# The preparation stage of a bidirectional RWKV-7 layer: v projected before the norm, low-rank maps in the bank of r

## The chip, the cores and the metric

The kernel runs on one core of a Trainium2 chip, as one launch. The time is device time in microseconds (us); the figure for a kernel is the median of its runs. The core has TensorE (PE, matrix multiply, writing to eight PSUM banks of 128 partitions by 512 float32), ScalarE (ACT, functions such as sigmoid and exponential), VectorE (DVE), GpSimd (POOL, elementwise work here) and SyncE (SP, which here issues all loads and stores of this stage). The engines run side by side and wait for one another only through semaphores.

## What is computed

One layer over 512 latent tokens and 256 context tokens of width 1024: a normalisation, one input projection that feeds a pooling mixer and a bidirectional RWKV-7 mixer with 16 heads of 64, a merge, and a mixture of 32 experts. The change lies in what is computed from the projections of r, k and v before the recurrence. Of the reference:

```python
def short_conv(u, w): ...          # 3 taps along the tokens, per channel
kk = heads(k * k_k)
kk = kk / jnp.maximum(jnp.linalg.norm(kk, axis=-1, keepdims=True), 1e-12)
for d in range(N_DIR):
    w_log = -jax.nn.softplus(-(w0[d] + jnp.tanh(xw[:, :, d]) @ w2[d])) - DECAY_OFFSET
    decay = jnp.exp(-jnp.exp(w_log))
    a = jax.nn.sigmoid(a0[d] + xa[:, :, d] @ a2[d])
    k_d = heads(k * (1.0 + (a - 1.0) * k_a))
    y, s_fin = rwkv7_scan(init_states[d], r_h, heads(decay), k_d, v_h, kk, kk * heads(a), reverse=(d == 1))
    bonus = (jnp.sum(r_h * k_d * r_k, axis=-1, keepdims=True) * v_h).reshape(b, t, D_RWKV)
```

Everything is float32.

## The kernel before

The kernel is a row of stages, with a barrier of all engines between them: `begin` and `low_rank_inputs` (normalised tokens `hT`, low-rank inputs `xw`, `xa`), `prepare` (this change), `recurrence`, `read_out`, `merge`, `project_out`, `route`, `experts`. The order of the work is written out by hand, engine by engine; there is no scheduler.

`prepare` makes one round for each of the eight blocks of 128 channels (`m`; two rounds, `u` = 0 and 1, in each pass of a hardware loop). The 768 tokens are split into 512 latent and 256 context ones. A round of PE is: the projection of k (`project("k")`, eight matmuls over the latent tokens, eight over the context ones), two low-rank maps for `a` (`low("a")`, one for each direction), the projection of r (latent alone), the sums of squares of k over each head (`norm`, a matmul with the mask `heads`), two low-rank maps for `w`, the projection of v, and a matmul that sums r*k over each head (`bonus`). A float32 matmul shows in the trace as two entries. ACT takes each result out of PSUM: `tap` copies a projection times the middle tap of the convolution, `sig` is the sigmoid of a low-rank map (two ACT instructions for each direction). It then squares (`ksq`), raises the norm to the power -1/2 by Ln and Exp (`rnorm`), and takes the exponentials of the summed decays (`exp0`, `exp1`). DVE adds the outer taps of the convolutions straight from PSUM (`conv_k`, `conv_r`, `conv_v`), scales k (`kraw`), guards the norm, sums the decays by a scan for each direction (`cum0`, `cum1`), multiplies r into k (`kds`), and builds the operands of the recurrence, `KR` and `BK`, for direction 0 (`dec0`) and 1 (`dec1`). POOL computes `kd0` and `kd1` from k and the sigmoids of `a`.

`Order` holds, for each engine, the list of results that a round posts; another engine waits for one of them by name, `value(name, m)` for this round and `value(name, m, 1)` for the round before. The eight banks are given out by hand: before, r has bank 0, k banks 1 and (context) 3, v banks 2 and the other half of 3, the low-rank maps banks 5, 6 for one direction and 4, 7 for the other, the norm reuses k's, the bonus bank 7. SP stores v and the operands to DRAM and loads the weights two rounds ahead (`w`, two buffers). After the eighth round PE projects the pooling mixer's input for three tiles of tokens (L434), with weights `w_pool`; their last part is loaded over a buffer that POOL reads until `kd1` of the eighth round (L371).

Of the kernel before, what the change touches and what calls it, by code (L numbers as in the profile page):

```python
# [15 lines left out]
ALU = mybir.AluOpType  # L16
ACT = mybir.ActivationFunctionType
AX = mybir.AxisListType
ds = bass.ds
# [3 lines left out]
KT = D // P  # L23
SEQ, CTX = 512, 256
TOK = CTX + SEQ
HD = 64
C = 64
# [259 lines left out]
def prepare(nc, g, I, w, par, wload):  # L287


    with ExitStack() as ctx:  # L290
        sb = lambda n, s, d=F32: ctx.enter_context(nc.sbuf_tensor(n, s, d))
        sem = lambda n: ctx.enter_context(nc.semaphore(n))
        rk = sb("pr_rk", [P, P])
        r, k, v = sb("pr_r", [P, TOK]), sb("pr_k", [P, TOK]), sb("pr_v", [P, TOK])
        kraw, ksq, kk = sb("pr_kraw", [P, TOK]), sb("pr_ksq", [P, TOK]), sb("pr_kk", [P, TOK])
        norm = sb("pr_norm", [P, TOK])
# [18 lines left out]
        INPUT = (B_K, B_R, B_V)  # L315
# [19 lines left out]
        with nc.Block() as block:  # L335
            @block.sync
            def _(sp):
# [10 lines left out]
                def store_operands(m, mt2, d):  # L348
                    sp.wait_ge(dve_s, dve_o.value(f"dec{d}", m))
                    for dst, src in ((g["kr_dram"], KR), (g["bk_dram"], BK)):  # L350
                        sp.dma_start(dst[d].rearrange("c p m n -> p c (m n)")[:, :, ds(mt2, 2 * C)],
                                     src[:, d, :, :, :].rearrange("p c b t -> p c (b t)")).then_inc(stored[d], 16)

                with sp.Fori(0, KT // 2 - 1) as i:
                    for u in range(2):
# [4 lines left out]
                        store_operands(m, mt2, 0)  # L360
# [5 lines left out]
                        store_operands(m, mt2, 1)  # L366
# [13 lines left out]
            def _(pe):  # L380
                pe_o.start(pe)
                with pe.Fori(0, KT // 2) as i:
                    for u in range(2):
# [4 lines left out]
                        def project(name):  # L388
# [3 lines left out]

                            if name == "k":
                                pe.wait_ge(dve_s, dve_o.value("conv_v", m, 1))
                            elif name == "v":
                                pe.wait_ge(dve_s, dve_o.value("guard", m))
# [15 lines left out]
                        pe.wait_ge(dve_s, dve_o.value("guard", m, 1))  # L412
# [15 lines left out]

                pe.wait_ge(g["wp_loaded"], 32)
                for t in range(3):  # L430
                    if t == 2:
                        pe.wait_ge(dve_s, dve_o.value("conv_v", KT - 1))
# [5 lines left out]
            def _(act):  # L438
                act_o.start(act)
                with act.Fori(0, KT // 2) as i:  # L440
                    for u in range(2):
# [28 lines left out]
                        sig("a1")  # L470
                        act.wait_ge(dve_s, dve_o.value("kraw", m))
                        act_o.done("ksq", act.activation(ksq[:, :], kraw[:, :], ACT.Square))
                        tap("r", "dec1")
                        sig("w0")
                        sig("w1")
                        act.wait_ge(dve_s, dve_o.value("guard", m))
                        act.activation(norm[:, :], norm[:, :], ACT.Ln)
                        act.drain()
                        act_o.done("rnorm", act.activation(norm[:, :], norm[:, :], ACT.Exp, scale=-0.5))
# [4 lines left out]
                        tap("v", "bonus")  # L484
# [21 lines left out]
            def _(dve):  # L506
# [10 lines left out]
                with dve.Fori(0, KT // 2) as i:  # L517
                    for u in range(2):
# [6 lines left out]
                        def conv(name):  # L525
                            _j, y, b, bc, q = mixed[name]
                            dve.wait_ge(act_s, act_o.value(f"tap_{name}", m))
# [9 lines left out]

                        conv("k")
                        dve.drain()
                        dve.tensor_scalar(k_ka[:, :], k[:, :], pr(P_KA), None, ALU.mult)  # L540
                        dve.tensor_scalar(k_rest[:, :], k[:, :], one_less[:, 0:1], None, ALU.mult)
                        dve.tensor_scalar(rk[:, :], heads, pr(P_RK), None, ALU.mult)
                        dve_o.done("kraw", dve.tensor_scalar(kraw[:, :], k[:, :], pr(P_KK), None, ALU.mult))  # L543
                        conv("r")
                        dve.wait_ge(pe_s, pe_o.value("norm", m))
                        for part, (a, n) in enumerate(parts):
                            last = dve.tensor_scalar(norm[:, a:a + n], NORM[part][:, 0:n], 1e-24, None, ALU.max)
                        dve_o.done("guard", last)
# [5 lines left out]
                        dve.wait_ge(pool_s, pool_o.value("kd1", m))  # L554
# [1536 lines left out]
```

## Time and profile before

| | us |
|---|---|
| median of 3 runs | 1564.72 |
| lowest to highest | 1561.89 to 1565.51 |
| the profiled execution | 1565.51 |
| span of that execution, first to last instruction | 1563.5 |
| mean granted TensorE clock | 0.939 of full |
| PE busy | 1338.7 (86%) |
| DVE busy | 634.8 (41%) |
| ACT busy | 561.8 (36%) |
| POOL busy | 234.9 (15%) |

The time of an execution lies about 2 us above its span. A profile's times start at the first instruction. The eight rounds of `prepare` run from 83 to 349 us, the three pooling tiles until 370, and the recurrence begins at 371. An entry of the timeline gives the start, the length, the engine, the line of the kernel, and in brackets how long the engine was idle before it and what ended that. Matmul entries overlap a little, so a step's length on PE is read from the start of one group to the start of the next. In the lists of order below, `waits pr_act` means a wait for a result that ACT posts, `pr_dve`, `pr_pe`, `pr_pool` likewise.

### The profile page before, as it was taken

The numbers are of one execution on the slowest core, as the hardware profiler recorded it, in microseconds if no ns is written. First come the engines' busy times: TensorE is split into PE (matmuls) and PEld (weight loads), VectorE is DVE, ScalarE is ACT, GpSimd is POOL, SyncE is SP. The second block draws the span as 40 slices with busy tenths as digits, with TensorE's granted clock in tenths as the row PEclk, the third lists the DMA queues.
The fourth block names the chain that finished last, engine by engine and source line by source line (L and its number), as shares of the span: only waits on it lengthen the run. The fifth ranks groups of instructions, "written<-read, shape, count | busy, mean of one in ns | idle before, by whom it ended". The sixth has DMA issues, their size and how long they took to land. (4 is left out here: it accounts for less than half of the span.)

```text
span 1563.5 us, 37612 instructions
## 1 busy us (share of the span) xinstructions
PE 1338.7 (86%) x16458; PEld 804.1 (51%) x16458; DVE 634.8 (41%) x982; ACT 561.8 (36%) x859; POOL 234.9 (15%) x191
## 2 busy tenths in 40 slices
PE   5889999999999999999997669899999559777780
PEld 2445555555888888888884224344434323222220
DVE  1357777773455544455442350533413330000004
ACT  4244454542655655565552560000002101111113
POOL 0011123112122433333310000000000011010002
PEclk9999999999999999999998889999999669998995
DMA  8205665546221222222205009644446369999985
GB/s 369 88 1 160 176 186 151 168 117 190 101 71 71 71 77 78 77 78 78 78 11 231 5 0 369 255 147 156 155 169 266 156 259 399 423 427 424 424 351 188
DMA packets 102761, 281.42 MB, mean 180 GB/s; under 512 B 18627, under 2 KB 67907, under 8 KB 88531
## 3 DMA queue, kind: packets, MB, share of 16 engines
q1 hardware_dynamic: 96660, 249.81, 43.0%
q0 software_dynamic: 5952, 29.36, 4.8%
q8 instruction: 126, 2.06, 0.5%
q14 instruction: 23, 0.19, 0.0%
HBM read 234.05 MB, written 53.49 MB: 184 GB/s over the span
## 5 line engine op out<-in xcount | busy, mean ns | idle before, releaser
L391 PE MATMUL pr_ps<-hT,pr_w 128*128 128x512 f32 x384 | 172.2, 602 | 4.0 <-DVEq L99 4.0
L972 DVE COPY_PREDICATED rc_T<-masks_sb,rc_ps 128x512 f32<-128x512 uint32 x96 | 65.2, 729 | 151.3 <-PE rc_ps L761 151.3
L391 PEld LDWEIGHTS pr_ps<-hT,pr_w 128*128 128x128 f32 x384 | 72.1, 191 | 94.9 <-issue 90.1
L1200 PE MATMUL mg_ps<-hT,mg_w 128*128 128x512 f32 x256 | 113.6, 602 | 3.2 <-PEq L1021 3.2
L1662 DVE TENSOR_TENSOR mg_w<-mg_w,ex_pgu 128x256 f32<-128x256 f32 x16 | 6.7, 422 | 192.4 <-ACT mg_w L1656 192.4
L1200 PEld LDWEIGHTS mg_ps<-hT,mg_w 128*128 128x128 f32 x256 | 49.5, 194 | 66.8 <-issue 66.8
L761 PE MATMUL rc_ps<-rc_T,rc_Z 64*64 64x64 f32 x3840 | 74.1, 221 | 6.8 <-issue 5.3
L1219 ACT ACTIVATE mg_sig<-mg_ps 128x512 f32<-128x512 f32 x16 | 9.6, 597 | 188.5 <-PE mg_ps L1200 188.5
L912 ACT ACTIVATE rc_G<-rc_ps 128x512 f32<-128x512 f32 x120 | 66.4, 599 | 24.0 <-PE rc_ps L761 23.3
L734 PE MATMUL rc_ps<-masks_sb,rc_T 128*128 128x128 f32 x480 | 67.6, 281 | 5.1 <-DVE rc_Tf L970 4.7
L761 PEld LDWEIGHTS rc_ps<-rc_T,rc_Z 64*64 64x64 f32 x3840 | 64.7, 134 | 13.3 <-issue 8.0
L501 POOL TENSOR_TENSOR pr_kd<-pr_rate,pool_space 128x768 f32<-128x768 f32 x16 | 29.0, 1812 | 279.5 <-DVE pr_kraw L543 279.5
L936 POOL TENSOR_TENSOR rc_Z<-rc_Z,masks_sb 64x512 f32<-64x512 f32 x48 | 64.4, 1341 | 42.6 <-ACT rc_Z L894 40.0
L914 ACT ACTIVATE rc_Tt<-rc_ps 128x512 f32<-128x512 f32 x120 | 66.8, 609 | 5.6 <-PE rc_ps L734 5.5
L894 ACT ACTIVATE rc_Z<-rc_ps 128x1024 f32<-128x1024 f32 (+1 forms) x48 | 41.5, 881 | 75.5 <-PE rc_ps L727 75.5
L1656 ACT ACTIVATE mg_w<-ex_pgu 128x256 f32<-128x256 f32 x16 | 6.1, 384 | 160.5 <-PE ex_pgu L1794 160.5
L761 PE MATMUL rc_ps<-rc_G,rc_Tt 64*64 64x64 f32 x3072 | 56.9, 221 | 3.9 <-issue 2.2
L1306 PE MATMUL po_ps<-pl_w_box,merged 128*128 128x512 f32 x128 | 57.3, 608 | 2.8 <-PEq L1155 2.8
L399 PE MATMUL pr_ps<-hT,pr_w 128*128 128x256 f32 x256 | 57.9, 379 | 0.0
L1200 PE MATMUL mg_ps<-rwkv_y,mg_w 128*128 128x512 f32 x128 | 57.6, 603 | 0.0
L734 PEld LDWEIGHTS rc_ps<-masks_sb,rc_T 128*128 128x128 f32 x480 | 51.2, 141 | 11.4 <-DVE rc_Tf L970 6.5
L761 PEld LDWEIGHTS rc_ps<-rc_G,rc_Tt 64*64 64x64 f32 x3072 | 50.3, 134 | 10.7 <-issue 5.3
(352 smaller groups left out, 2608.4 us busy)
## 6 DMA issues: line engine op xcount, KB each, us to landing
bonus_sb<-in_ada_w SPq DMA_DIRECT2D x16, 1024.0 KB, 7.0
mg_w<-in_w_merge SPq DMA_DIRECT2D x8, 1792.0 KB, 7.4
pr_w<-in_w_prep SPq DMA_DIRECT2D x8, 1664.0 KB, 9.7
kr_chunks<-pr_KR SPq DMA_DIRECT2D x16, 768.0 KB, 4.2
bk_chunks<-pr_BK SPq DMA_DIRECT2D x16, 768.0 KB, 6.5
rc_BK<-bk_chunks SPq DMA_DIRECT2D x24, 512.0 KB, 4.2
rc_KR<-kr_chunks SPq DMA_DIRECT2D x24, 512.0 KB, 4.3
rwkv_y<-in_w_experts SPq DMA_DIRECT2D x5, 2048.0 KB, 17.7
```

Of the source, the lines that this page charges most:

```text
L391: last = pe.matmul(lat_bank[:, :], wv[:, j * KT + kt, :], hT[:, kt, lat], start=(kt == 0), stop=(kt == KT - 1))
L399: last = pe.matmul(ctx_bank[:, 0:CTX], wv[:, j * KT + kt, :], hT[:, kt, 0:CTX], start=(kt == 0), stop=(kt == KT - 1))
L501: pool.tensor_tensor(kd[:, d, :], rate[:, d, :], k_ka[:, :], ALU.mult)
L734: last = pe.transpose(out[:, q // Q, q % Q * P:q % Q * P + P], src(q), g["ident"])
L761: last = pe.matmul(out[to, k, q * C:q * C + C], lhs(at, q, s, b), rhs(at, q, s, b), start=True, stop=True)
L894: act.activation(Z[u][:, d // 2, :, at:at + Q, 0:w], src.rearrange("p b (j n) -> p b j n", n=P)[:, :, :, 0:w], ACT.Copy).then_inc(act_s, 1)
L912: act.activation(G[:, d, :, :, :], src[:, :, 0:Q * C].rearrange("p s (q t) -> p s q t", q=Q), ACT.Copy).then_inc(act_s, 1)
L914: act.activation(Tt[:, d, :, :, :], turned, ACT.Copy).then_inc(act_s, 1)
L936: pool.tensor_tensor(first, first, both[OWN[side], 0:C].unsqueeze(1).unsqueeze(1).to_broadcast([HD, 2, Q, C]), ALU.mult)
L972: dve.copy_predicated(T[u][:, d, :, :, :].rearrange("p q b t -> p b q t"), level(int(s[1:]), d), by_side).then_inc(dve_s, 1)
L1200: last = pe.matmul(ps[u][j][:, :], w[:, u, w0 + k, :], rhs, start=(k == 0), stop=(k == n - 1))
L1306: last = pe.matmul(ps[t % 2][:, h * 512:h * 512 + 512], merged[:, k, t * P:t * P + P], w[:, k, h * 512:h * 512 + 512], start=(k == 0), sto ...
```

## The change

Within `prepare` four things change.

- **Banks.** The low-rank maps' second pair is banks 0 and 7 instead of 4 and 7, so direction 0 of `a` and direction 1 of `w` write r's bank. The context part of k moves to bank 3 and that of v to bank 4, whole banks. The norm goes to banks 5 and 6, which the `w` maps of direction 0 have just used.
- **PE's order.** Before: k, a, r, norm, w, v, bonus. Now: k, a, r, v, w, norm, bonus. PE waits for `sig_a0` ahead of r and for `sig_w0` ahead of the norm. Its waits inside the projections of k and v are gone.
- **ACT, DVE.** ACT now does r's and v's copies early and the norm's power between the exponentials of direction 0 and those of direction 1. DVE does `kds` and `conv_v` ahead of the scans, guard and bonus behind them, instead of `conv_v` and bonus between `dec0` and `dec1`.
- **SP.** v is stored first, then the next weights are loaded, then both operand pairs are stored. In the last round the load of the last part of `w_pool` stands behind the store of v. PE waits for `conv_v` of the last round ahead of all three pooling tiles.

```diff
-        B_R, B_K, B_V = bank[0:3]
-        B_KC, B_VC = bank[3][:, 0:CTX], bank[3][:, CTX:2 * CTX]
-        PAIR = [(bank[5], bank[6]), (bank[4], bank[7])]
-        NORM = (B_K, B_KC)
+        B_R, B_K, B_V, B_KC, B_VC = bank[0:5]
+        PAIR = [(bank[5], bank[6]), (B_R, bank[7])]
...
-        pe_o = Order(pe_s, ["k", "a0", "a1", "r", "norm", "w0", "w1", "v", "bonus"])
-        act_o = Order(act_s, ["tap_k", "sig_a0", "sig_a1", "ksq", "tap_r", "sig_w0", "sig_w1", "rnorm", "exp0", "exp1", "tap_v"])
-        dve_o = Order(dve_s, ["conv_k", "kraw", "conv_r", "guard", "cum0", "cum1", "kds", "kk", "dec0", "conv_v", "bonus", "dec1"])
+        pe_o = Order(pe_s, ["k", "a0", "a1", "r", "v", "w0", "w1", "norm", "bonus"])
+        act_o = Order(act_s, ["tap_k", "sig_a0", "sig_a1", "tap_r", "ksq", "tap_v", "sig_w0", "sig_w1", "exp0", "rnorm", "exp1"])
+        dve_o = Order(dve_s, ["conv_k", "kraw", "conv_r", "kds", "conv_v", "cum0", "cum1", "guard", "bonus", "kk", "dec0", "dec1"])
...
                 for m in (KT - 2, KT - 1):
+                    store(m, m * C)
                     if m == KT - 1:
                         sp.wait_ge(pool_s, pool_o.value("kd1", m))
                         sp.dma_start(g["w_pool"][:, 0:LATE_K, :], I["w_pool"][:, 0:LATE_K, :]).then_inc(g["wp_loaded"], 16)
-                    store_operands(m, m * 2 * C, 0)
-                    store(m, m * C)
-                    store_operands(m, m * 2 * C, 1)
+                    store_operands(m, m * 2 * C)
...
-                        pe.wait_ge(dve_s, dve_o.value("guard", m, 1))
+                        pe.wait_ge(dve_s, dve_o.value("conv_k", m, 1))
                         project("k")
                         pe.wait_ge(dve_s, dve_o.value("bonus", m, 1))
                         pe.wait_ge(act_s, act_o.value("sig_w1", m, 1))
                         low("a")
+                        pe.wait_ge(act_s, act_o.value("sig_a0", m))
                         project("r")
-                        pe.wait_ge(act_s, act_o.value("ksq", m))
+                        pe.wait_ge(dve_s, dve_o.value("conv_v", m, 1))
+                        project("v")
+                        pe.wait_ge(act_s, act_o.value("sig_a1", m))
+                        pe.wait_ge(dve_s, dve_o.value("conv_r", m))
+                        low("w")
+                        pe.wait_ge(act_s, act_o.value("sig_w0", m))
                         for part, (a, n) in enumerate(parts):
-                            last = pe.matmul(NORM[part][:, 0:n], heads, ksq[:, a:a + n], start=True, stop=True)
+                            last = pe.matmul(PAIR[0][part][:, 0:n], heads, ksq[:, a:a + n], start=True, stop=True)
                         pe_o.done("norm", last)
-                        low("w")
-                        project("v")
...
+                            if d == 0:
+                                act.wait_ge(dve_s, dve_o.value("guard", m))
+                                act.activation(norm[:, :], norm[:, :], ACT.Ln)
+                                act.drain()
+                                act_o.done("rnorm", act.activation(norm[:, :], norm[:, :], ACT.Exp, scale=-0.5))
```

How the instructions stand on the engines; `pr_ps0` to `pr_ps7` are the banks.

PE in the first round, from the `a` maps into the projection of r, before:

```order
L408 MATMUL pr_ps4<-xa_sb,pr_w 128x512 [waits pr_act]
L408 MATMUL pr_ps5<-xa_sb,pr_w 128x512
L408 MATMUL pr_ps7<-xa_sb,pr_w 128x256
L408 MATMUL pr_ps6<-xa_sb,pr_w 128x256
L391 MATMUL pr_ps0<-hT,pr_w 128x512 x8
L418 REGISTER_ALU
```

and now:

```order
L400 MATMUL pr_ps0<-xa_sb,pr_w 128x512 [waits pr_act]
L400 MATMUL pr_ps5<-xa_sb,pr_w 128x512
L400 MATMUL pr_ps7<-xa_sb,pr_w 128x256
L400 MATMUL pr_ps6<-xa_sb,pr_w 128x256
L409 REGISTER_ALU
L388 MATMUL pr_ps0<-hT,pr_w 128x512 [waits pr_act]
L388 MATMUL pr_ps0<-hT,pr_w 128x512 x7
```

The bank that the first `a` map fills is the one that r is projected into, and r's first matmul has a wait for ACT.

PE in the same round behind the projection of v, now:

```order
L400 MATMUL pr_ps5<-xw_sb,pr_w 128x512 [waits pr_dve]
L400 MATMUL pr_ps0<-xw_sb,pr_w 128x512
L400 MATMUL pr_ps6<-xw_sb,pr_w 128x256
L400 MATMUL pr_ps7<-xw_sb,pr_w 128x256
L416 REGISTER_ALU
L418 MATMUL pr_ps5<-pr_ksq,masks_sb 128x512 [waits pr_act]
L418 MATMUL pr_ps6<-pr_ksq,masks_sb 128x256
L420 REGISTER_ALU
L421 REGISTER_ALU [waits pr_act]
```

The `w` maps and the norm, which stood ahead of v, stand behind it, and the norm's bank 5 is that of the first `w` map, with a wait for ACT.

ACT in the same round from the sigmoids of `w` on, before:

```order
L464 ACTIVATE pr_s<-pr_ps4,pr_par 128x512 [waits pr_pe]
L464 ACTIVATE pr_s<-pr_ps7,pr_par 128x256
L476 REGISTER_ALU
L477 ACT_TABLE_LOAD
L477 ACTIVATE pr_norm<-pr_norm 128x768 [waits pr_dve]
L479 ACT_TABLE_LOAD
L479 ACTIVATE pr_norm<-pr_norm 128x768
L481 REGISTER_ALU
L482 ACTIVATE pr_e0<-pr_cum 128x768 [waits pr_dve]
L483 ACTIVATE pr_e1<-pr_cum 128x768
```

and now:

```order
L459 ACTIVATE pr_s<-pr_ps0,pr_par 128x512 [waits pr_pe]
L459 ACTIVATE pr_s<-pr_ps7,pr_par 128x256
L473 REGISTER_ALU
L474 ACT_TABLE_LOAD
L474 ACTIVATE pr_e0<-pr_cum 128x768 [waits pr_dve]
L475 ACTIVATE pr_e1<-pr_cum 128x768
L477 REGISTER_ALU
L478 ACT_TABLE_LOAD
L478 ACTIVATE pr_norm<-pr_norm 128x768 [waits pr_dve]
L480 ACT_TABLE_LOAD
L480 ACTIVATE pr_norm<-pr_norm 128x768
```

A table load stands ahead of the first exponential as well as ahead of the logarithm and of the power, three behind the sigmoids where there were two.

SP in the last round (the stores of `v`, `KR` and `BK` and the load of `w_pool`), before:

```order
L371 DMA pool_space<-in_w_pool 128x1536 [waits pr_pool]
L351 DMA kr_chunks<-pr_KR 128x12x128 [waits pr_dve]
L351 DMA bk_chunks<-pr_BK 128x12x128
L345 DMA v_chunks<-pr_v 128x12x64 [waits pr_dve]
L351 DMA kr_chunks<-pr_KR 128x12x128 [waits pr_dve]
L351 DMA bk_chunks<-pr_BK 128x12x128
```

and now:

```order
L343 DMA v_chunks<-pr_v 128x12x64 [waits pr_dve]
L370 DMA pool_space<-in_w_pool 128x1536 [waits pr_pool]
L350 DMA kr_chunks<-pr_KR 128x12x128 [waits pr_dve]
L350 DMA bk_chunks<-pr_BK 128x12x128
L350 DMA kr_chunks<-pr_KR 128x12x128 [waits pr_dve]
L350 DMA bk_chunks<-pr_BK 128x12x128
```

The load of `w_pool` moved behind the store of v.

## Rows read from the trace of the kernel before

**Rows 1.** Page, slices: the granted TensorE clock, in tenths.
```profile
PEclk9999999999999999999998889999999669998995
```

**Rows 2.** Windows, us: busy time by engine, instructions, granted clock, DMA share, GB/s.
```profile
95.50:128.50 33.00, 33.00 (x105) 17.52 (x104) 24.53 (x37) 16.10 (x23) 7.19 (x4) 1.00 0.27 67
...
293.70:326.70 33.00, 33.00 (x105) 17.52 (x104) 24.53 (x37) 16.10 (x23) 7.20 (x4) 1.00 0.64 197
```

**Rows 3.** Timeline, PE, last round: start us, length us, line, tiles, count.
```profile
316.26 7.03 PE L391 MATMUL pr_ps<-hT,pr_w 128*128 128x512 f32 x16
...
326.67 1.56 PE L408 MATMUL pr_ps<-xa_sb,pr_w 64*128 64x512 f32 x8
...
328.16 7.13 PE L391 MATMUL pr_ps<-hT,pr_w 128*128 128x512 f32 x16
...
335.13 1.45 PE L420 MATMUL pr_ps<-pr_ksq,masks_sb 128*128 128x512 f32 x4
...
336.51 1.56 PE L408 MATMUL pr_ps<-xw_sb,pr_w 64*128 64x512 f32 x8
...
338.00 7.13 PE L391 MATMUL pr_ps<-hT,pr_w 128*128 128x512 f32 x16
...
348.43 1.02 PE L426 MATMUL pr_ps<-pr_rkd,pr_rk 128*128 128x512 f32 x2
...
349.29 20.76 PE L434 MATMUL pr_ps<-pool_space,hT 128*128 128x512 f32 x48
```

**Rows 4.** Timeline, ACT, last round.
```profile
326.78 0.69 ACT L453 ACTIVATE pr_k<-pr_ps,pr_par 128x512 f32<-128x512 f32 x1 [10.12 <-PE pr_ps L399]
...
327.85 1.28 ACT L464 ACT_TABLE_LOAD   x1
...
329.14 2.00 ACT L464 ACTIVATE pr_rate<-pr_ps,pr_par 128x512 f32<-128x512 f32 x4
...
338.11 2.00 ACT L464 ACTIVATE pr_s<-pr_ps,pr_par 128x512 f32<-128x512 f32 x4 [2.09 <-PE pr_ps L408]
...
341.41 0.84 ACT L477 ACTIVATE pr_norm<-pr_norm 128x768 f32<-128x768 f32 x1
...
344.35 0.83 ACT L482 ACTIVATE pr_e<-pr_cum 128x768 f32<-128x768 f32 x1
```

**Rows 5.** Timeline, DVE and POOL, last round.
```profile
327.86 2.35 DVE L533 SCALAR_TENSOR_TENSOR pr_k<-pr_ps,pr_par,pr_k 128x511 f32<-128x511 f32 x4 [2.98 <-ACT pr_k L455]
...
337.54 1.01 DVE L547 TENSOR_SCALAR pr_norm<-pr_ps 128x512 f32<-128x512 f32 x2
...
338.04 1.81 POOL L503 TENSOR_TENSOR pr_kd<-pr_kd,pool_space 128x768 f32<-128x768 f32 x1
...
339.19 3.92 DVE L553 TENSOR_TENSOR_SCAN pr_cum<-pr_reset,pr_s 128x768 f32<-128x768 f32 x2 [0.64 <-ACT pr_s L464]
...
343.04 0.66 DVE L555 TENSOR_TENSOR pr_rkd<-pr_kd 128x512 f32<-128x512 f32 x1
...
344.48 0.96 DVE L559 TENSOR_TENSOR pr_kk<-pr_kraw,pr_norm 128x768 f32<-128x768 f32 x1
...
345.54 0.96 DVE L566 SCALAR_TENSOR_TENSOR pr_bb<-pr_kk,pr_rate 128x768 f32<-128x768 f32 x1
...
349.07 0.95 DVE L575 TENSOR_TENSOR pr_BK<-pr_kd,pr_e 128x768 f32<-128x768 f32 x1
```

**Rows 6.** Timeline of the v store; DMA issues 280 to 380: KB, us to landing.
```profile
352.32 1.83 SPq L345 DMA_DIRECT2D v_chunks<-pr_v  x1
...
v_chunks<-pr_v SPq DMA_DIRECT2D x3, 384.0 KB, 6.5
...
pool_space<-in_w_pool SPq DMA_DIRECT2D x1, 768.0 KB, 4.3
```

**Rows 7.** Timeline, PE, after idle times elsewhere, which the brackets give.
```profile
83.24 8.82 PE L391 MATMUL pr_ps<-hT,pr_w 128*128 128x512 f32 x16 [3.99 <-DVEq L99]
...
924.98 1.13 PE L1066 MATMUL ro_var<-mg_w,mean_w 128*128 128x512 f32 x2 [2.56 <-ACT mg_w L1091]
```

More of the change, by code:

```diff
@@ L346, in store, with store_operands @@
                                  v[:, :].rearrange("p (c t) -> p c t", t=C)).then_inc(vstored, 16)
[L348 to L352, printed above, removed]
+                def store_operands(m, mt2):
+                    for d in range(2):
+                        sp.wait_ge(dve_s, dve_o.value(f"dec{d}", m))
+                        for dst, src in ((g["kr_dram"], KR), (g["bk_dram"], BK)):
+                            sp.dma_start(dst[d].rearrange("c p m n -> p c (m n)")[:, :, ds(mt2, 2 * C)],
+                                         src[:, d, :, :, :].rearrange("p c b t -> p c (b t)")).then_inc(stored[d], 16)
                 with sp.Fori(0, KT // 2 - 1) as i:
@@ L359, in _ @@
                         nxt_p = sp.snap(i * 2 * P * NPAR + (u + 2) * P * NPAR)
-                        store_operands(m, mt2, 0)
                         store(m, mt)
@@ L470, in _ @@
                         sig("a1")
+                        tap("r", "dec1")
                         act.wait_ge(dve_s, dve_o.value("kraw", m))
                         act_o.done("ksq", act.activation(ksq[:, :], kraw[:, :], ACT.Square))
-                        tap("r", "dec1")
+                        tap("v", "bonus")
                         sig("w0")
                         sig("w1")
[L476 to L479, printed above, removed]
                         for d in range(2):
@@ L524, in _ @@
                         dve.tensor_scalar(one_less[:, :], pr(P_KA), -1.0, 1.0, ALU.mult, ALU.add)
-                        def conv(name):
+                        for name in ("k", "r", "v"):
                             _j, y, b, bc, q = mixed[name]
+                            if name == "v":
+                                dve.wait_ge(pool_s, pool_o.value("kd1", m))
+                                dve.tensor_tensor(rkd[:, :], kd[:, 0, lat], kd[:, 1, lat], ALU.add)
+                                dve.drain()
+                                dve_o.done("kds", dve.tensor_tensor(rkd[:, :], rkd[:, :], r[:, lat], ALU.mult))
                             dve.wait_ge(act_s, act_o.value(f"tap_{name}", m))
@@ L536, in conv @@
                             dve_o.done(f"conv_{name}", last)
[L538 to L548, printed above, removed]
+                            if name == "k":
+                                dve.drain()
+                                dve.tensor_scalar(k_ka[:, :], k[:, :], pr(P_KA), None, ALU.mult)
+                                dve.tensor_scalar(k_rest[:, :], k[:, :], one_less[:, 0:1], None, ALU.mult)
+                                dve.tensor_scalar(rk[:, :], heads, pr(P_RK), None, ALU.mult)
+                                dve_o.done("kraw", dve.tensor_scalar(kraw[:, :], k[:, :], pr(P_KK), None, ALU.mult))
                         for d in range(2):
@@ L553, in _ @@
                             dve_o.done(f"cum{d}", dve.tensor_tensor_scan(cum[:, d, f], rs[:, f], s_dec[:, d, f], 0.0, ALU.mult, ALU.add))
-                        dve.wait_ge(pool_s, pool_o.value("kd1", m))
-                        dve.tensor_tensor(rkd[:, :], kd[:, 0, lat], kd[:, 1, lat], ALU.add)
                         dve.drain()
-                        dve_o.done("kds", dve.tensor_tensor(rkd[:, :], rkd[:, :], r[:, lat], ALU.mult))
+                        dve.wait_ge(pe_s, pe_o.value("norm", m))
+                        for part, (a, n) in enumerate(parts):
+                            last = dve.tensor_scalar(norm[:, a:a + n], PAIR[0][part][:, 0:n], 1e-24, None, ALU.max)
+                        dve_o.done("guard", last)
+                        dve.wait_ge(pe_s, pe_o.value("bonus", m))
+                        dve_o.done("bonus", dve.tensor_tensor(g["bonus"][:, ds(mreg, 1), :], B_BONUS[:, :].unsqueeze(1), v[:, lat].unsqueeze(1), ALU.mult))
                         dve.wait_ge(act_s, act_o.value("rnorm", m))
@@ L575, in _ @@
                             dve_o.done(f"dec{d}", dve.tensor_tensor(BK[:, d, :, u, :], chunks(kd[:, d, :]), chunks(e_out[:, :]), ALU.mult))
-                            if d == 0:
-                                conv("v")
-                                dve.drain()
-                                dve.wait_ge(pe_s, pe_o.value("bonus", m))
-                                dve_o.done("bonus", dve.tensor_tensor(g["bonus"][:, ds(mreg, 1), :], B_BONUS[:, :].unsqueeze(1), v[:, lat].unsqueeze(1), ALU.mult))
 def recurrence_units():
```

12 lines of the change are left out of this document (3 added, 9 removed).

## The prediction

> **What bounds the kernel now.** Only the preparation stage is changed, so I looked there alone, first for the engine without gaps. The windows show PE busy for 33.00 of 33.00 us in a round, DVE for 24.5, ACT for 16 to 17, POOL for 7.2, with the clock granted in full; the first and the last of seven such windows stand in [rows 2], and the other five read the same. The DMA share there is about a half, and no PE wait for a load appears. PE is the bound, and whatever makes it wait lengthens the stage one for one. The next stages begin behind a barrier, so a later end of this stage moves all of them.
>
> PE's round is the difference of starts in [rows 3]: k 10.41 (326.67 - 316.26), the two `a` maps 1.49, r 6.97, the norm 1.38, the `w` maps 1.49, v 10.43 (348.43 - 338.00), bonus 0.86. The sum is 33.03. The changed round has the same matmuls, so these lengths stay, in another order: k, a, r, v, w, norm, bonus. What may be added are waits. I therefore followed each new wait to the instruction that posts it.
>
> **The wait ahead of r.** Before, r had a bank of its own and started as the `a` maps ended. Now it needs the first sigmoid of `a`, since that empties r's bank. ACT starts to copy k at 326.78, 0.11 behind the end of k's issue on PE, loads a table at 327.85 and starts the sigmoids at 329.14 [rows 4]. There are four in 2.00 us, two for each direction, a long one and a short one; the first two end about 1.05 in (as k's copies, of the same sizes, take 1.07 up to the table load). The first sigmoid is thus posted at 330.19, and PE resumes about 0.08 later, which is an estimate from the 0.03 to 0.11 by which engines follow one another here (326.78 behind 326.67; 327.86 on DVE behind the end of k's copies, [rows 5]). In the profile before, r starts at 328.16. The wait is 330.27 - 328.16 = 2.11 us a round. ACT's chain k copy, table, sigmoid can't start sooner, since the copy waits for the whole of k. Bounds: without the table load it would be 0.8; with the clock fallen behind it (below) 3.9.
>
> The row shows that the sigmoids begin 1.29 us behind the start of the table load, so the switch costs 1.28 and nothing behind it [rows 4]. The Trainium skill, "ScalarE: Activation LUTs", section "What ACT_TABLE_LOAD costs", puts a switch at 1283 ns and a drain of some 1380 ns more. By that rule the wait would be 3.49 and eight rounds would cost 11 us more; by the trace they don't. I take the trace.
>
> **The wait ahead of the norm.** The norm now writes the bank of the first `w` map, and waits for its sigmoid. Before, ACT started that sigmoid at 338.11, 0.11 behind the end of the maps' issue at 338.00 [rows 3, 4]. ACT is free by then also in the new order: v's copies end 0.11 + 1.07 = 1.18 behind the end of v, the maps 1.49 + 0.11 = 1.60 behind it, and no table is loaded between (both sides are copies and sigmoids, as in the lists of order). The sigmoid is posted 1.05 later and PE resumes at 0.11 + 1.05 + 0.08 = 1.24 behind the `w` maps. That is 1.24 us a round. Bounds: 0 if the sigmoid were out of the way, 2.2 if both directions' sigmoids had to pass first.
>
> Bonus needs the second sigmoid (0.11 + 2.00 = 2.11 behind the maps); the norm ends at 1.24 + 1.38 = 2.62, so it covers this. The waits of v, of the `w` maps and of k are for results that DVE posts 10 us or more ahead, as the next part shows.
>
> Eight rounds: 8 x (2.11 + 1.24) = 26.8 us. The new round is 36.4.
>
> **Whether DVE keeps up.** In the old order DVE had an idle 2.98 ahead of k's convolution [rows 5]; the new order strings everything from v on behind one another. Counted from the end of v's issue (zero): v's copies end at 1.2; its convolution 2.35, as k's, to 3.5; two scans of 4.0 to 7.5; guard 1.0 to 8.6; Ln, table and Exp up to `kk`, 344.48 - 341.41 = 3.07, to 11.6 (the new table load and direction 0's two exponentials of 0.83, [rows 4], fit between the first scan at 5.5 and the guard: 5.5 + 1.6 + 1.28 = 8.4); `kk` to the first operand step 1.06, to 12.7; each direction 350.02 - 345.54 = 4.48, to 21.7. Then k's convolution of the next round up to POOL's last result, 339.85 - 327.86 = 12.0, to 33.9; `kds` 344.48 - 343.04 = 1.44, to 35.3 [rows 5]. Only then may v's next convolution start, which by PE's clock is at 36.4 + 1.2 = 37.6. So this ring closes in 34.1 us against PE's 36.4: 2.3 us a round are to spare. It also says that the stage wouldn't get back to 33.03 even without the two waits. The bonus result that frees bank 7 comes at about 9.3, wanted at 15.4; `conv_v` at 3.5, wanted 20 us later; `conv_r` at about 29, wanted at 36.4. The stores and the weights' load have their old round or more to land, at a DMA share of about a half [rows 2], so I cost them at nothing.
>
> **The end of the stage.** Before, the last part of `w_pool` was issued at POOL's last result, about 9 us ahead of PE's need at 349.29. Now it stands on SP behind the store of v. That store waits for `conv_v`, 3.5 behind the end of v, and occupies SP's queue for 1.83 [rows 6]. The load then takes 4.3 to land: 3.5 + 1.8 + 4.3 = 9.6. PE is through with bonus at 1.49 + 1.24 + 1.38 + 0.86 = 4.97, so the three pooling tiles start 4.7 us late. Bounds: if the store takes the queue for a moment only, 3.2; if the load waits until the store has landed (6.5), 9.3. From the other side the store of direction 1's operands, issued at 21.7 and landing about 6.5 later (as v's), at 28.2, replaces the end of the tiles at 4.97 + 20.76 = 25.7 if the load were immediate, so no less than 2.5 is lost. Behind an idle 3.99 us the first sixteen entries took 8.82 instead of 7.03 [rows 7, 3], the half clock for a while: 1.8 us more. Together 6.5, between 2.5 and 11. The tiles then end at 4.97 + 6.5 + 20.76 = 32.2, behind the stores.
>
> **Sum.** 26.8 + 6.5 = 33.3 us on the profiled execution's 1565.5 makes 1598.8. That execution was 0.8 above the median, so I predict 1598. Its own range: the two waits 8 x 3.0 to 3.9, the end 2.5 to 11, which gives 1591 to 1607.
>
> **The rivals.**
> A. The clock falls at the waits too. For it: behind 3.99 us of idle it was low for a while. Against it: behind 2.56 us of idle two entries took 1.13 [rows 7], the full clock's price, and mine are 2.1 and 1.2 us. Price: 1.8 us in each round behind the longer wait, 8 x 1.8 = 14, so 1612. The Trainium skill, "TensorE: Matmul & The Clock Gate", section "HAM oscillation — how this bites in real kernels", describes a kernel that falls to the half clock at every one of its waits. Chance 0.08.
> B. A table switch holds up more than the row says when the sigmoid is urgent, for instance by its own length again: 8 x 1.28 = 10, so 1608. Against it: the same pair stands in [rows 4] with nothing between. Chance 0.03.
> C. The DVE and POOL ring becomes the bound. The 2.3 us to spare are used up by drains and by ACT's alternation of Ln and exponentials, and PE waits for `kds` or `conv_v`. Each us beyond costs 8; at a ring of 38 it is 8 x 1.6 = 13, so 1611. Chance 0.06.
> D. PE's entries overlap and their ends are modelled, so the waits are partly covered, and the ring is all that binds: 8 x 1.1 = 9 and an end of 2.5 make 1576. Chance 0.03.
> E. Not slower: the later stages give the time back. The granted clock is under nine tenths in seven of the forty slices [rows 1], four at 0.8, two at 0.6 and one at 0.5, each 39 us. At most 39 x (0.8 + 0.8 + 0.5) = 82 us lie there. If another phase behind a later start returned more than 33 of them, the kernel would be no slower, at 1564. For it: the clock is not fixed. Against it: these slices have PE waiting for others, so that the low clock often costs nothing, and nothing in them changes. Chance 0.02, half of it within the noise.
> That the change doesn't do what it says is not open: the lists of order show both waits and both banks. The forecast keeps 0.78.
>
> **The numbers.** The range is 1590 to 1611: the forecast's own and most of A, B and C. What a measurement of this kernel can tell from no change is about 0.2%, or 3 us. Slower by more has 0.98 (all but E), within it 0.01, faster 0.01.
>
> **What would show it.** In the profile after, the round should be 36.4 us with PE busy about 33 of them; PE idle about 2.1 ahead of r for a sigmoid of `a`, eight times, and about 1.2 ahead of the norm for a sigmoid of `w`; the granted clock at 1.00 in the eight rounds; four table loads on ACT in a round instead of three; DVE reaching `kds` before v's copies are there; an idle PE of about 5 us ahead of the pooling tiles, ended by a DMA. Wrong would be: a round over 37 with PE waiting for DVE (C), entries of r at twice their length (A), a PE without idle times ahead of r (D), or a difference of the stages behind the barrier (E).

## The result and the profile after

| | before | changed |
|---|---|---|
| median, us | 1564.52 | 1606.73 |
| lowest to highest | 1561.89 to 1565.51 | 1603.24 to 1610.82 |
| ratio, 95% interval | | 1.0273 (1.0246 to 1.0301) |
| the profiled execution | 1565.51 | 1617.86 |
| mean granted clock | 0.939 | 0.932 |

The median before is over four runs here and over three in the table ahead of the prediction, hence 0.2 us less. The kernel became slower by 42 us. The forecast was 1598 in a range of 1590 to 1611. Its sign, its two waits and its wait at the end of the stage came as worked out; 9 us are missing, and the experiments were chiefly about these.

The profiled execution of the changed kernel is 11 us over its own median, and the spread of its runs is 7.6 us where it was 3.6. Its trace can therefore be used step by step, but its total can't be set against a median.

PE in the changed kernel's first round; the columns are as in [rows 3], the brackets give PE's idle time and what ended it:

```profile
85.29 9.62 PE L388 MATMUL pr_ps<-hT,pr_w 128*128 128x512 f32 x16 [4.01 <-DVEq L99]
...
98.30 1.56 PE L400 MATMUL pr_ps<-xa_sb,pr_w 64*128 64x512 f32 x8
...
101.88 14.00 PE L388 MATMUL pr_ps<-hT,pr_w 128*128 128x512 f32 x32 [2.02 <-ACT pr_rate L459]
...
119.26 1.56 PE L400 MATMUL pr_ps<-xw_sb,pr_w 64*128 64x512 f32 x8
...
121.96 1.56 PE L418 MATMUL pr_ps<-pr_ksq,masks_sb 128*128 128x512 f32 x4 [1.14 <-ACT pr_s L459]
...
123.35 1.02 PE L422 MATMUL pr_ps<-pr_rkd,pr_rk 128*128 128x512 f32 x2
...
134.62 1.56 PE L400 MATMUL pr_ps<-xa_sb,pr_w 64*128 64x512 f32 x8
```

Between the `a` maps and r there are 101.88 - 98.30 = 3.58 us, where the maps take 1.49 [rows 3]: a wait of 2.09. Between the `w` maps and the norm there are 2.70, a wait of 1.21. From one `a` maps to the next the round is 36.32, against 33.03 before. The 14.00 us are r and the latent part of v in one group, 32 entries.

The same places in the seventh round:

```profile
321.35 1.56 PE L400 MATMUL pr_ps<-xa_sb,pr_w 64*128 64x512 f32 x8
...
324.93 15.70 PE L388 MATMUL pr_ps<-hT,pr_w 128*128 128x512 f32 x32 [2.02 <-ACT pr_rate L459]
...
359.37 1.56 PE L400 MATMUL pr_ps<-xa_sb,pr_w 64*128 64x512 f32 x8
```

The waits are the same, but the 32 entries took 15.70 and the round 38.02. PE was slow at the start of r. The windows over the first seven microseconds of r in the first round and in the seventh, and over what follows in the seventh (busy times of PE, weight load, DVE, ACT, POOL, then the granted clock, DMA share, GB/s), say why:

```profile
101.90:108.90 7.00, 7.00 (x17) 3.17 (x18) 1.87 (x4) 0.87 (x2) 4.68 (x3) 1.00 0.00 0
324.90:331.90 7.00, 6.97 (x13) 2.97 (x14) 6.46 (x13) 0.92 (x2) 0.05 (x1) 0.76 1.04 281
331.90:340.00 8.10, 8.10 (x20) 3.59 (x19) 2.13 (x3) 1.42 (x2) 7.15 (x4) 1.00 0.83 270
```

In the first round the clock is granted in full; in the seventh it is 0.76 of full over these seven microseconds, a mixture of 1.2 and 2.4 GHz, and full again behind them. This happened in the third, fourth, fifth, seventh and eighth rounds: 1.70 us each.

The waits of PE and of DVE over the whole stage (total, times, longest):

```profile
DVE pr_v L534 <- ACT pr_v L450: 34.9, 8, 7.4
...
DVE pr_rkd L525 <- POOL pr_kd L499: 26.3, 8, 4.9
...
PE pr_ps L388 <- ACT pr_rate L459: 16.2, 8, 2.0
...
PE pr_ps L418 <- ACT pr_s L459: 9.1, 8, 1.1
...
PE pr_ps L429 <- DMA pool_space<-in_w_pool: 4.6, 1, 4.6
```

PE waits for ACT sixteen times and once for a DMA, never for DVE within a round; DVE itself waits 34.9 us for v's copies and 26.3 us for POOL. The end of the stage, PE and SP, and the load's time to landing (last column):

```profile
386.13 1.02 PE L422 MATMUL pr_ps<-pr_rkd,pr_rk 128*128 128x512 f32 x2
...
391.73 23.72 PE L429 MATMUL pr_ps<-pool_space,hT 128*128 128x512 f32 x48 [4.58 <-DMA pool_space<-in_w_pool]
...
416.38 4.10 PE L835 MATMUL rc_ps<-pool_space,hT 128*128 128x512 f32 x9 [0.93 <-PEq L333]
```

```profile
385.61 0.37 SPq L343 DMA_DIRECT2D v_chunks<-pr_v  x1
...
386.03 0.75 SPq L370 DMA_DIRECT2D pool_space<-in_w_pool  x1
...
pool_space<-in_w_pool SPq DMA_DIRECT2D x1, 768.0 KB, 5.6
```

Bonus ends its issue at 386.13 + 0.86 = 386.99. The tiles begin 4.74 later, as the load lands (386.03 + 5.6), and take 23.72 us instead of the 20.76 of [rows 3].

From the start of the first k to the first matmul of the recurrence, the stage took 370.98 - 83.24 = 287.7 us before and 416.38 - 85.29 = 331.1 now, 43.4 more. The parts: 8 x (2.09 + 1.21) = 26.4 for the waits, 5 x 1.70 = 8.5 for the slow clock behind the wait ahead of r, 4.7 for the wait ahead of the tiles, 3.0 for the slow clock in them, and 0.8 for a slower first k. They sum to 43.4. Nothing of the stage is left unexplained, but the last 0.8 us are not the change's doing: sixteen entries of the first k took 9.62 us in this trace, and 8.82 or 8.83 in the kernel before and in all eight variants below. The whole profiled execution is 52.3 us longer than that of the kernel before: 43.4 in the stage, 2.1 ahead of it (85.29 against 83.24) and 6.9 behind it.

### The profile page after: what moved, and what is told of

It is laid out like the page before. It is cut to its first block and busy times, and to the rows that moved or that the text cites. A ratio compares the mean times of both kernels' runs of the same rounds, so it can differ in the third digit from the quotient of the medians.

```text
span 1615.8 us, 37637 instructions
## 1 busy us (share of the span) xinstructions
PE 1353.4 (84%) x16458; PEld 808.5 (50%) x16458; DVE 629.2 (39%) x982; ACT 572.2 (35%) x867; POOL 235.9 (15%) x191
## 5 line engine op out<-in xcount | busy, mean ns | idle before, releaser
L388 PE MATMUL pr_ps<-hT,pr_w 128*128 128x512 f32 x384 | 179.3, 626 | 20.2 <-ACT pr_rate L459 16.2
L388 PEld LDWEIGHTS pr_ps<-hT,pr_w 128*128 128x128 f32 x384 | 76.1, 200 | 118.9 <-issue 94.7
L906 ACT ACTIVATE rc_G<-rc_ps 128x512 f32<-128x512 f32 x120 | 66.5, 599 | 29.4 <-PE rc_ps L755 28.7
L728 PEld LDWEIGHTS rc_ps<-masks_sb,rc_T 128*128 128x128 f32 x480 | 52.3, 143 | 11.0 <-DVE rc_Tf L964 6.8
```

What stands on the lines that cost most here:

```text
L388: last = pe.matmul(lat_bank[:, :], wv[:, j * KT + kt, :], hT[:, kt, lat], start=(kt == 0), stop=(kt == KT - 1))
L728: last = pe.transpose(out[:, q // Q, q % Q * P:q % Q * P + P], src(q), g["ident"])
L906: act.activation(G[:, d, :, :, :], src[:, :, 0:Q * C].rearrange("p s (q t) -> p s q t", q=Q), ACT.Copy).then_inc(act_s, 1)
```

## The experiments

The first four ran on one chip, beside seven runs of the kernel before with a median of 1574.7 us; the last four on one, where its median was 1570.4. Both are above the 1564.5 of the chip of the first comparison, so only ratios, and differences from the kernel before on the same chip, are compared. Rounds are read from each trace, from one `a` maps to the next. The length of a stage is set against the 287.7 us of the one trace of the kernel before.

| kernel | ratio to before (95%) | difference, us | rounds, us | rounds with the clock fallen |
|---|---|---|---|---|
| changed | 1.0273 (1.0246 to 1.0301) | 42 | 36.33, 38.02 | 5 of 8 |
| e1_r_bank | 1.0087 (1.0054 to 1.0120) | 14 | 34.24 | 0 |
| e2_norm_bank | 1.0236 (1.0205 to 1.0266) | 35 | 36.05, 37.75 | 6 of 8 |
| e3_both_banks | 1.0090 (1.0057 to 1.0123) | 13 | 33.97 | 0 |
| e4_table_early | 1.0130 (1.0098 to 1.0161) | 20 | 35.44 | 0 |
| e5_wpool_first | 1.0234 (1.0212 to 1.0255) | 38 | 36.33, 38.02 | 5 of 8 |
| e6_long_wait | 1.0409 (1.0385 to 1.0434) | 64 | 39.22 to 40.88 | 8 of 8 |
| e8_rbank_wpool | 1.0088 (1.0066 to 1.0109) | 14 | 34.24 | 0 |
| e10_ring | 1.0132 (1.0111 to 1.0154) | 21 | 34.24, then 35.4 | 0 |

### Taking away the wait ahead of r

```diff
-        B_R, B_K, B_V, B_KC, B_VC = bank[0:5]
-        PAIR = [(bank[5], bank[6]), (B_R, bank[7])]
+        B_R, B_K, B_V = bank[0:3]
+        B_KC, B_VC = bank[3][:, 0:CTX], bank[3][:, CTX:2 * CTX]
+        PAIR = [(bank[5], bank[6]), (bank[4], bank[7])]
...
-                        pe.wait_ge(act_s, act_o.value("sig_a0", m))
                         project("r")
```

The edit also gives back the waits for DVE inside the projections of k and v, since their context parts share a bank again, and one of the pooling tiles then uses r's bank.

> The changed kernel with banks as before for the projections and the low-rank maps (context parts of k and v share bank 3, second pair banks 4 and 7), so that PE no longer waits for the first sigmoid of a ahead of r; all orders stay as changed. Theory (two waits in each round, and the clock falling behind the longer one in five of eight rounds): the round becomes 36.33 - 2.09 = 34.24 us, the clock stays at 1.00 in all rounds, the kernel takes 1606.7 - 8 x 2.09 - 8.5 = about 1582 us. Rival (the ring over DVE and POOL is the bound): the round stays near 36 with PE waiting for DVE, and the time near 1600. Rival (the shorter wait of 1.2 us is enough for the clock to fall): 1.7 us more in some rounds, about 1590.

The first two rounds of it on PE:

```profile
97.17 1.56 PE L405 MATMUL pr_ps<-xa_sb,pr_w 64*128 64x512 f32 x8
...
98.66 14.00 PE L389 MATMUL pr_ps<-hT,pr_w 128*128 128x512 f32 x32
...
118.74 1.56 PE L422 MATMUL pr_ps<-pr_ksq,masks_sb 128*128 128x512 f32 x4 [1.14 <-ACT pr_s L463]
...
131.41 1.56 PE L405 MATMUL pr_ps<-xa_sb,pr_w 64*128 64x512 f32 x8
```

r follows the maps after 1.49 us, the 32 entries take 14.00 in all rounds, and the round is 34.24, as expected to the hundredth. PE never waits for DVE. The stage is 304.1 us, 16.4 over before: 8 x 1.21 = 9.7 for the norm, 4.95 between the end of bonus and the tiles, 1.8 of slow clock in them (22.54 us instead of 20.76). So sharing r's bank with an `a` map cost 16.7 us for its wait and, as the clock now fell in no round, the 8.5 us of the clock in the rounds. The difference of 14 us in the times agrees with the trace within its interval (8 to 19), and the rival of a ring that keeps the round near 36 falls. Behind the wait that is left, 1.14 us of idle PE, the clock fell in none of the eight rounds.

### Taking away the wait ahead of the norm, and both

```diff
-                        pe.wait_ge(act_s, act_o.value("sig_w0", m))
-                        for part, (a, n) in enumerate(parts):
-                            last = pe.matmul(PAIR[0][part][:, 0:n], heads, ksq[:, a:a + n], start=True, stop=True)
+                        pe.wait_ge(act_s, act_o.value("ksq", m))
+                        for part, (a, n) in reversed(list(enumerate(parts))):
+                            last = pe.matmul(bank[4][:, 0:n], heads, ksq[:, a:a + n], start=True, stop=True)
```

This is the edit of e2_norm_bank, which also lets k's and v's contexts share bank 3, as e1_r_bank does, and has DVE's guard read bank 4. e3_both_banks is e1_r_bank with the norm in r's bank.

> The changed kernel with the norm written to bank 4, which the shared bank 3 of the contexts frees; the context part of the norm is overwritten by the latent part, so its values are wrong and the matmuls are as many. PE no longer waits for the first sigmoid of w ahead of the norm; the wait ahead of r stays. Theory: a wait of about 0.8 us ahead of bonus (second sigmoid of w, posted 2.11 us behind the maps, plus 0.08, less the norm's 1.38) takes its place, so the round falls by only 0.4 us, to 35.9, and the time to about 1603. Rival (the wait was worth its whole length): 35.1 and about 1597.

> Both: banks as in e1_r_bank, and the norm in r's bank (context part overwritten as in e2_norm_bank, values wrong, matmuls as many). No wait of PE for a sigmoid but the one ahead of bonus. Theory: PE's round is 33.03 + 0.8 = 33.85 us, and the ring over DVE, ACT and POOL read from the changed trace (345.21 to 378.8 = 33.6 us) lies just under it; the clock stays at 1.00; time about 1606.7 - 8 x 2.48 - 8.5 = 1578. Rival (the forecast's ring of 34.1): round 34.1 with PE waiting for DVE, about 1580. Rival (no wait is left): 33.03, about 1572.

The second round of e2_norm_bank, one with the clock fallen, and the first of e3_both_banks:

```profile
134.40 15.69 PE L389 MATMUL pr_ps<-hT,pr_w 128*128 128x512 f32 x32 [2.02 <-ACT pr_rate L464]
...
154.97 1.56 PE L423 MATMUL pr_ps<-pr_ksq,masks_sb 128*128 128x256 f32 x4
...
157.19 1.12 PE L427 MATMUL pr_ps<-pr_rkd,pr_rk 128*128 128x512 f32 x2 [0.67 <-ACT pr_s L464]
```

```profile
116.91 1.56 PE L422 MATMUL pr_ps<-pr_ksq,masks_sb 128*128 128x256 f32 x4
...
119.14 1.12 PE L426 MATMUL pr_ps<-pr_rkd,pr_rk 128*128 128x512 f32 x2 [0.67 <-ACT pr_s L465]
```

The norm now follows the `w` maps at once, but bonus waits 0.67 us for the second sigmoid of `w`: it starts 2.22 us behind the norm, where in the changed kernel it starts 1.39 behind it (123.35 - 121.96). The warm round of e2_norm_bank is 36.05, so the wait of 1.21 was worth 0.28 us, less than the 0.4 expected: from the norm to bonus 2.22 - 1.39 = 0.83 took the place of 1.21, and from bonus to the next k PE took 0.96 instead of 0.86. The round of e3_both_banks is 33.97 (33.85 expected). A wait that is taken away is worth its length only if nothing stands close behind it: here ACT's four sigmoids take 2.0 us and nothing on PE but the norm's 1.4 covers them. Putting the `w` maps behind v costs about a microsecond a round whichever bank the norm has. The clock fell in six rounds of e2_norm_bank, whose idle times are 2.02 and 0.67, and in none of e3_both_banks, which has the 0.67 alone.

### The table load

```diff
+                        act.activation(tiny[:, :], pr(P_KK), ACT.Sigmoid)
                         tap("k", "kraw")
```

`tiny` is a column of its own.

> The changed kernel with one more ACT instruction a round, a sigmoid of one column ahead of the copy of k, so that the sigmoid table is loaded while ACT waits for k; banks and orders stay as changed. Theory (the table load costs its 1.28 us ahead of r and nothing behind it): the wait ahead of r falls from 2.09 to 0.8, the round to 35.05 us, the clock stays at 1.00, time about 1606.7 - 10.2 - 8.5 = 1588. Rival (a switch holds ACT longer than its load): the wait ahead of r goes away wholly, round 34.24, about 1582. Rival (the falls of the clock don't hang on the wait's length): the rounds keep losing 1.7 us in five of eight, about 1597.

ACT and PE in a round of it:

```profile
342.99 0.69 ACT L449 ACTIVATE pr_k<-pr_ps,pr_par 128x512 f32<-128x512 f32 x1 [1.32 <-PE pr_ps L392]
...
344.47 1.99 ACT L460 ACTIVATE pr_rate<-pr_ps,pr_par 128x512 f32<-128x512 f32 x4 [0.43 <-PE pr_ps L401]
```

```profile
342.88 1.56 PE L401 MATMUL pr_ps<-xa_sb,pr_w 64*128 64x512 f32 x8
...
345.57 4.99 PE L389 MATMUL pr_ps<-hT,pr_w 128*128 128x512 f32 x11 [1.14 <-ACT pr_rate L460]
```

The table load is gone from between the copy of k and the sigmoids, yet the wait fell by 0.88 and not by 1.28. The sigmoid began at 344.47, 0.10 behind the end of the `a` maps' issue (342.88 + 1.49 = 344.37) and not behind the copies, which ended at 344.04. It has two predecessors, and with the table out of the way the maps are the later. The expectation had followed one of them. As the maps stand in the way, this run doesn't test its second expectation, a switch that holds ACT longer than its load. The changed kernel's own trace speaks against it, where the sigmoid starts 1.30 behind the start of the load:

```profile
321.46 0.69 ACT L448 ACTIVATE pr_k<-pr_ps,pr_par 128x512 f32<-128x512 f32 x1 [1.54 <-PE pr_ps L391]
...
322.53 1.28 ACT L459 ACT_TABLE_LOAD   x1
...
323.83 2.00 ACT L459 ACTIVATE pr_rate<-pr_ps,pr_par 128x512 f32<-128x512 f32 x4
```

With both waits at 1.14 the clock fell in no round, so 0.88 us less of wait was worth 0.88 x 8 = 7 us and the 8.5 us of the clock in the rounds. The stage's trace is 25.7 us over before, at the upper end of the time's interval (15 to 25).

### The load of w_pool

```diff
                 for m in (KT - 2, KT - 1):
-                    store(m, m * C)
                     if m == KT - 1:
                         sp.wait_ge(pool_s, pool_o.value("kd1", m))
                         sp.dma_start(g["w_pool"][:, 0:LATE_K, :], I["w_pool"][:, 0:LATE_K, :]).then_inc(g["wp_loaded"], 16)
+                    store(m, m * C)
                     store_operands(m, m * 2 * C)
```

> The changed kernel with the load of the last part of w_pool issued at POOL's last result again, ahead of the store of v; all else as changed. Theory: the idle time of 4.6 us ahead of the pooling tiles goes, and with it the slow clock in them (23.72 us for what took 20.76), so the tiles start as bonus ends and the stage is 4.7 + 3.0 = 7.7 us shorter; the eight rounds keep their two waits and lose 1.7 us in most of them. Beside the kernel before it should be 42 - 8 = 34 us slower. Rival (the stores of the last operands end the stage then): the gain is smaller, 5 to 6 us, with the barrier waiting for a store.

```profile
385.00 20.76 PE L429 MATMUL pr_ps<-pool_space,hT 128*128 128x512 f32 x48
...
409.82 2.90 PE L835 MATMUL rc_ps<-pool_space,hT 128*128 128x512 f32 x3 [4.06 <-PEq L333]
```

```profile
401.83 1.60 SPq L350 DMA_DIRECT2D bk_chunks<-pr_BK  x1
...
bk_chunks<-pr_BK SPq DMA_DIRECT2D x1, 768.0 KB, 7.5
```

The tiles start as bonus ends and take 20.76 us. But the last store of the operands is issued at 401.83 and lands more than 7 us later, at about 409; the tiles had ended at 405.8, PE sat idle for 4.06, and the recurrence's first matmuls then ran at the slow clock (sixteen entries took 8.58 us, and 7.10 in the changed kernel). The stage's end is 385.00 to 409.82, 24.8 us, where the changed kernel took 29.4 and the kernel before 21.7. The gain is 4.6 and not 7.7: the rival's mechanism holds, though its 5 to 6 were too much as well. Behind the late load stands the store of the late `dec1`, which the forecast had used only as a lower bound. Its bound was 2.5 us; it measured 3.1.

### A longer wait

```diff
                         tap("k", "kraw")
+                        act.activation(tiny[:, :], pr(P_KK), ACT.Ln)
```

> The changed kernel with one more ACT instruction a round, a logarithm of one column behind the copy of k, which brings two table loads instead of one ahead of the sigmoid; the wait ahead of r grows from 2.02 to about 3.5 us. Theory (whether the clock falls behind a wait depends on its length: never at 1.14, in five or six of eight rounds at 2.02): it falls in all eight rounds, each at least 36.33 + 1.5 + 1.7 = 39.5 us, and the kernel takes 12 us more for the waits and 3 to 5 us more for the clock than the changed one, about 58 us over the kernel before. Rival (the falls are chance, about two in three whatever the wait): some rounds stay at 37.8.

The longest and the shortest start of r among its eight rounds, and ACT in the second of them:

```profile
222.62 17.05 PE L389 MATMUL pr_ps<-hT,pr_w 128*128 128x512 f32 x32 [3.52 <-ACT pr_rate L460]
...
263.49 15.39 PE L389 MATMUL pr_ps<-hT,pr_w 128*128 128x512 f32 x32 [3.52 <-ACT pr_rate L460]
```

```profile
259.59 1.28 ACT L465 ACT_TABLE_LOAD   x1
260.88 0.20 ACT L465 ACTIVATE pr_1ka<-pr_par 128x1 f32<-128x1 f32 x1
261.09 1.28 ACT L460 ACT_TABLE_LOAD   x1
262.39 2.00 ACT L460 ACTIVATE pr_rate<-pr_ps,pr_par 128x512 f32<-128x512 f32 x4
```

The wait is 3.52 us in each round, and the 32 entries took 15.39 to 17.05 instead of 14.00 in all eight. The clock fell each time; falls that come by chance in two rounds of three would do that with a chance of 0.04. The price was larger too: 19.6 us over the eight rounds, 2.4 each, where it had been 1.7. That is 11 us more than in the changed kernel where 3 to 5 were expected, and the kernel was 64 us over before, not 58. The wait grew by 1.50 us, which is one more load of 1.28, the logarithm of 0.20 and next to nothing behind the load.

### What is left, and the ring

> As e1_r_bank (no wait ahead of r), and the load of w_pool ahead of the store of v as in e5_wpool_first. What is left of the change is the order of PE, ACT and DVE with the wait ahead of the norm. Theory: rounds of 34.24, pooling tiles without idle time or slow clock; over the kernel before 8 x 1.21 = 9.7 us, plus nothing. Rival (something else in the new order costs): clearly more than 10 us. Rival (the later stages differ between chips and runs so much that the rest can't be told): the interval holds 0 to 20 us.

The stage is 383.59 - 83.11 = 300.5 us, 12.7 over before: 9.7 for the norm's wait and 3.1 at the end, which is the store of the operands, as in e5_wpool_first. The time agrees (14 us, interval 10 to 17). "Plus nothing" was wrong by these 3 us.

```diff
+                            if d in (0,):
+                                dve.tensor_tensor_scan(cum[:, d, f], rs[:, f], s_dec[:, d, f], 0.0, ALU.mult, ALU.add)
+                                dve.drain()
```

> As e1_r_bank, with the scan of direction 0 done twice by DVE (1.7 us more of DVE in a round; DVE's busy share stays well under PE's). Theory (a ring from v's convolution over the scans, the norm, the operands, the next k and POOL back to v's convolution closes in 33.6 us, just under PE's 34.24): the ring becomes 35.3 us and binds, the round is 35.3, with PE waiting for DVE's kds ahead of bonus; 8 us more than e1_r_bank. Rival (no such ring; DVE has 10 us to spare in a round, so 1.7 are hidden): the round stays at 34.24.

PE in the sixth and seventh rounds of e10_ring (bonus), with the starts of the `a` maps:

```profile
268.52 1.56 PE L405 MATMUL pr_ps<-xa_sb,pr_w 64*128 64x512 f32 x8
...
292.46 1.12 PE L426 MATMUL pr_ps<-pr_rkd,pr_rk 128*128 128x512 f32 x2 [0.81 <-DVE pr_rkd L531]
...
303.84 1.56 PE L405 MATMUL pr_ps<-xa_sb,pr_w 64*128 64x512 f32 x8
...
327.86 1.13 PE L426 MATMUL pr_ps<-pr_rkd,pr_rk 128*128 128x512 f32 x2 [0.89 <-DVE pr_rkd L531]
...
339.24 1.56 PE L405 MATMUL pr_ps<-xa_sb,pr_w 64*128 64x512 f32 x8
```

The first three rounds are 34.24: there DVE uses up what it has in hand. In the fourth PE waits 0.44 us for `kds`, and from then on 0.8 to 0.9, with rounds of 35.3 to 35.4. That is the ring: 1.7 us more of DVE made it bind, though DVE is busy for less than three quarters of a round. The stage is 311.6 us, 7.5 more than that of e1_r_bank, which has all but the scan: 5.2 in the rounds and 2.3 at the end, where the load of `w_pool` stands behind a later `conv_v` (7.17 us of idle PE instead of 4.78). The 8 us expected were to be in the rounds alone. The median is 8 over that of e8_rbank_wpool on the same chip, where the traces differ by 11.

None of these beats the kernel before. It has no idle time on PE in this stage [rows 2], and no variant of the new order reached its 33.03.

## Why the prediction was right, and where it was short

- **The bound, and PE's round.** Right. The steps kept their lengths and the warm round is 36.33, forecast 36.4.
- **The wait ahead of r.** Forecast 2.11, measured 2.09, eight times. Its cause is the shared bank (e1_r_bank). The working followed the table load alone, and its bound of 0.8 without the load was too low for that: e4_table_early measured 1.21, since the end of the maps stands only 0.9 us ahead of the load's. The price of a switch was taken from the trace, and that held: 1.30 us from the load's start to the sigmoid's in the changed kernel, and 1.50 us for one more load with a short logarithm in e6_long_wait. The Trainium skill, "ScalarE: Activation LUTs", section "What ACT_TABLE_LOAD costs", adds a drain of some 1380 ns to each switch; no trace here shows one. Rival B falls.
- **The wait ahead of the norm.** Forecast 1.24, measured 1.21. That a second wait stands right behind it was said for the new order and was right: it is covered by the norm, and is what appears when the first is removed.
- **Whether DVE keeps up.** Right for the kernel (PE never waits for DVE) and a little too careful: the ring closes in 33.6 us (345.21 to 378.79) and not in 34.1. Of the 34.1 the scans' 4.0 should have been 3.4, and 0.2 is a slip in the sum (21.7 + 12.0 is 33.7); the other terms came out 0.3 longer. e10_ring confirms the ring. ACT has its four table loads a round. Rival C falls; at the round of 34.24 of e1_r_bank only 0.6 us would be to spare. DVE in the trace after:

```profile
345.21 2.35 DVE L534 SCALAR_TENSOR_TENSOR pr_v<-pr_ps,pr_par,pr_v 128x511 f32<-128x511 f32 x4 [4.38 <-ACT pr_v L450]
...
378.10 0.69 DVE L527 TENSOR_TENSOR pr_rkd<-pr_rkd,pr_r 128x512 f32<-128x512 f32 x1
```

- **The end of the stage, wait.** Forecast 4.7, measured 4.7, in part by luck, from terms that erred in opposite directions: the store of v occupied SP's queue for 0.37 us and not 1.83, and the load took 5.6 to land and not 4.3. In [rows 6] the 1.83 belonged to a store behind two others; the new order changed what it stood behind, and the load now had the store before it.
- **The end, clock.** Forecast 1.8, measured 3.0. The row of 3.99 us of idle [rows 7] was the nearest, and the idle was 4.6. Its length alone doesn't set the price: behind 4.78 us of idle the tiles took 22.54 in e1_r_bank, 1.8 more than at the full clock, and behind 4.79 us 23.80 in e2_norm_bank, 3.0 more.
- **The clock in the rounds.** This is the step that failed. The forecast set it at nothing and rival A at 0.08, since behind one idle time of 2.56 us the clock had stayed up [rows 7]. A single row was read as if it gave a limit. In fact the clock fell behind 2.02 us in five of eight rounds, in two other kernels in six and in five, and never behind 1.14. It cost 8.5 us, which with 1.2 more for the tiles and 0.8 at the first k, less 0.4 in the waits, is the 10.1 us by which the stage was longer than forecast (43.4 against 33.3). Rival A's mechanism was real and its price right (1.70 against 1.8 a fall), but it came in part of the rounds, and the forecast had all or none. The Trainium skill, "TensorE: Matmul & The Clock Gate", section "HAM oscillation — how this bites in real kernels", tells of a kernel that falls back at each wait; here that is what e6_long_wait does, and the changed kernel does it part of the time.
- **Rivals D and E.** D falls: the idle times stand in full in the trace. E falls: the stage is 43.4 us longer in the traces and the medians differ by 42, so next to nothing came back. The single profiled executions took 1192.5 us from the barrier on before and 1199.4 after. The eight variants took 1192.4 (e2_norm_bank) to 1198.9 (e3_both_banks) there, so the new order doesn't always bring the 7 us; the medians don't show them. As the other seven lie between 1197.0 and 1198.9 and the kernel before was traced once, what makes them is open.

What stays open is which rounds the clock falls in. The pattern differs between the changed kernel (third, fourth, fifth, seventh, eighth) and e5_wpool_first (second, fourth, fifth, seventh, eighth) with the same waits; no run here traces one kernel often enough to show what decides. Nor does the spread of the changed kernel's runs, 7.6 us, tell of it: the seven runs of the kernel before beside the first four variants spread over 7.9.

## What to carry to other kernels

In a stage that keeps PE busy without a gap, ask of every bank that gets a second user who empties it and how soon, and add each wait in full. Work out all predecessors of the instruction that is waited for, and the wait that stands second: removing the first is worth only the distance between them. Where PE gets a wait as long as the 2.02 us here, set down the fall of the clock as a price of its own with a chance for each occurrence (here 16 of 24 rounds), since one row in which it did not fall shows no limit.

## What the runs showed of the hardware

- PE's granted clock behind a wait in otherwise unbroken work: never fallen behind 1.14 us (e1_r_bank, e4_table_early, e8_rbank_wpool, e10_ring), fallen in five, six and five of eight behind 2.02 (the changed kernel, e2_norm_bank, e5_wpool_first), in eight of eight behind 3.52 (e6_long_wait). A fall cost 1.7 us behind 2.02 and 1.4 to 3.05 behind 3.52.
- PE resumes less than 0.1 us behind the sigmoid that it waits for, so a late sigmoid is paid in full: in the changed kernel's seventh round the first two sigmoids, which take 1.05 together, end at 323.83 + 1.05 = 324.88, and r starts at 324.93.
- A store of 384 KB took SP's queue for 0.37 us with nothing close ahead of it and 1.83 behind two stores of 768 KB [rows 6], and landed in 3.4 us instead of 6.5. A load of 768 KB issued 0.4 us behind it landed in 5.6 instead of 4.3.
- The same kernel before had medians of 1564.5, 1570.4 and 1574.7 us in three comparisons, which is why differences were taken within one chip alone.
